# One decoder layer on eight cores: weights stored per load, each partition's row in one piece

## What was changed

The host cuts each weight matrix into the column blocks that the kernel loads, and stores each block as 128 rows, one per partition, with that partition's 16 (or 8) pieces behind each other. A load then reads one contiguous row of 32 KB (512 columns), 16 KB (256 columns or a branch weight) or 21 KB (key and indexer) for a partition. Key and indexer weights lie together and are one load with one semaphore; the value weights are the other, in a tile of their own. SyncE's wait ahead of x of tile 2, and TensorE's ahead of its first projection, are now on the joint load. All other loads keep their number, size, order and waits.

```diff
@@ -32,6 +32,11 @@
 
 R_INV, R_GK, R_GQ, R_GIK, R_BIK = (0, 24), (24, 152), (152, 280), (280, 344), (344, 408)
 NROWS = 408
+
+COLS512 = [("in", c) for c in (O_IQ, O_IQ + 512, O_BQ, O_BQ + 512, O_MQ, O_MQ + 512, O_MZ, O_MZ + 512, O_AV, O_AV + 512)]
+COLS512 += [("in", o + 512 * q) for o in (O_GM, O_GA) for q in range(4)] + [("out", 512 * q) for q in range(4)]
+COLS256 = [("in", o + 256 * q) for o in (O_BZ, O_AU, O_AZ) for q in range(4)] + [("in", O_GB + 256 * q) for q in range(8)] + [("mkv", 256 * q) for q in range(8)]
+BRANCH512 = [(w, 512 * q) for q in range(4) for w in "bma"]
 
 SCORE_UNIT = 2.0 ** -60
 
@@ -151,12 +156,11 @@
         self.xown = di("xown", [NOWN, D])
         self.pos_d = di("pos", [128, 32], I32)
         self.rows_d = di("rows", [128, NROWS])
-        self.w_in = di("w_in", [D, D_IN])
-        self.w_a = di("w_a", [1024, D])
-        self.w_b = di("w_b", [1024, D])
-        self.w_m = di("w_m", [1024, D])
-        self.w_out = di("w_out", [D, D])
-        self.w_mkv = di("w_mkv", [D, 2048])
+        self.w_kik = di("w_kik", [128, 16 * 336])
+        self.w_v = di("w_v", [128, 16 * 256])
+        self.w_512 = di("w_512", [len(COLS512), 128, 16 * 512])
+        self.w_256 = di("w_256", [len(COLS256), 128, 16 * 256])
+        self.w_branch = di("w_branch", [len(BRANCH512), 128, 8 * 512])
         self.memx = di("memx", [256, D])
         self.gbc_d = di("gbc", [128, D])
         self.gmem_d = di("gmembc", [128, D])
@@ -208,7 +212,8 @@
         xs_top = m.top
         self.xs = [m.tile(f"xs{i}", [D], BF16) for i in range(3)]
         self.gain = m.tile("gain", [D], F32)
-        self.wkv = m.tile("wkv", [16, 592], BF16)
+        self.wkik = m.tile("wkik", [16, 336], BF16)
+        self.wv = m.tile("wv", [16, 256], BF16)
         self.cos24 = m.tile("cos24", [32, 24], F32)
         self.sin24 = m.tile("sin24", [32, 24], F32)
         self.rt = [m.tile(f"rt{i}", [128], F32) for i in range(4)]
@@ -376,12 +381,11 @@
 
 
 
-    def pool_w(self, e, j, dram, col0, ncols, free):
+    def pool_w(self, e, j, col0, free):
 
         if free is not None:
             e.wait_ge(*self.PE.at(*free))
-        src = dram.rearrange("(c p) n -> p c n", p=128)[:, :, col0:col0 + ncols]
-        e.dma_start(out=self.wbuf[j % 2][:, :, 0:ncols], in_=src).then_inc(self.W[j % 2].mark("w", j), 16)
+        e.dma_start(out=self.wbuf[j % 2].rearrange("p c n -> p (c n)"), in_=self.w_512[COLS512.index(("in", col0))]).then_inc(self.W[j % 2].mark("w", j), 16)
 
 
 
@@ -424,9 +428,9 @@
         for t in range(32):
             if t == 2:
 
-                e.wait_ge(*self.WKV[1].at("ik"))
+                e.wait_ge(*self.WKV[0].at("k"))
             if t == 3:
-                e.wait_ge(*self.WKV[2].at("v"))
+                e.wait_ge(*self.WKV[1].at("v"))
             if t >= 4:
                 e.wait_ge(*self.DVE.at("k", "xs", t - 4))
             e.dma_start(out=self.x[t % 4], in_=self.xall[t * 128:(t + 1) * 128, :]).then_inc(self.X[t % 4].mark("k", t), 16)
@@ -444,10 +448,8 @@
         return self.xs[t % 3] if t < 32 else self.xs[2]
 
     def pool_wkv(self, e):
-        wv3 = self.w_in.rearrange("(c p) n -> p c n", p=128)
-        e.dma_start(out=self.wkv[:, :, 0:256], in_=wv3[:, :, O_BK:O_BK + 256]).then_inc(self.WKV[0].mark("k"), 16)
-        e.dma_start(out=self.wkv[:, :, 256:336], in_=wv3[:, :, O_IK:O_IK + 80]).then_inc(self.WKV[1].mark("ik"), 16)
-        e.dma_start(out=self.wkv[:, :, 336:592], in_=wv3[:, :, O_BV:O_BV + 256]).then_inc(self.WKV[2].mark("v"), 16)
+        e.dma_start(out=self.wkik.rearrange("p c n -> p (c n)"), in_=self.w_kik).then_inc(self.WKV[0].mark("k"), 16)
+        e.dma_start(out=self.wv.rearrange("p c n -> p (c n)"), in_=self.w_v).then_inc(self.WKV[1].mark("v"), 16)
 
     def pe_tr(self, e, t):
         e.wait_ge(*self.DVE.at("k", "xs", t))
@@ -471,15 +473,14 @@
                 self.pe_ktr(e, (t - 7) // 4)
             if t == 0:
                 e.wait_ge(*self.WKV[0].at("k"))
-                e.wait_ge(*self.WKV[1].at("ik"))
             e.wait_ge(*self.ACT.at("k", "hT", t))
             e.wait_ge(*self.DVE.at("k", "hT", t))
             h = self.h_of(t)
             n = 336 if self.own(t) else 320
-            self.pe_proj(e, ("k", "k", t), (self.DVE, "k", "ikn", t), lambda k: h[:, k, :], lambda k: self.wkv[:, k, 0:n], n=n)
+            self.pe_proj(e, ("k", "k", t), (self.DVE, "k", "ikn", t), lambda k: h[:, k, :], lambda k: self.wkik[:, k, 0:n], n=n)
             if t == 0:
-                e.wait_ge(*self.WKV[2].at("v"))
-            self.pe_proj(e, ("k", "v", t), (self.ACT, "k", "V", t), lambda k: h[:, k, :], lambda k: self.wkv[:, k, 336:592], n=256)
+                e.wait_ge(*self.WKV[1].at("v"))
+            self.pe_proj(e, ("k", "v", t), (self.ACT, "k", "V", t), lambda k: h[:, k, :], lambda k: self.wv[:, k, :], n=256)
 
     def pe_ktr(self, e, g):
         b, before = self.banks.take(("k", "ktr", g), (self.DVE, "k", "kT", g))
@@ -1044,10 +1045,9 @@
         else:
             e.wait_ge(*self.DVE.at("k", "xs", 31))
         kind, c = self.loads[q]
-        dram = self.w_mkv if kind in ("km", "vm") else self.w_in
         col0 = {"bz": O_BZ, "km": 0, "vm": 1024, "au": O_AU, "az": O_AZ, "gate": O_GB}[kind] + (c % 4 if kind == "bz" else c) * 256
-        src = dram.rearrange("(c p) n -> p c n", p=128)[:, :, col0:col0 + 256]
-        e.dma_start(out=self.wf[self.fill_slot(q)], in_=src).then_inc(self.WF[self.fill_slot(q)].mark(q), 16)
+        src = self.w_256[COLS256.index(("mkv" if kind in ("km", "vm") else "in", col0))]
+        e.dma_start(out=self.wf[self.fill_slot(q)].rearrange("p c n -> p (c n)"), in_=src).then_inc(self.WF[self.fill_slot(q)].mark(q), 16)
 
     def pe_fill(self, e, u, k):
         kind, (c, hs) = self.fill_kind(u), self.fill_where(u)
@@ -1382,26 +1382,26 @@
 
     def weights(self):
         w = {}
-        w["mq", 0] = (1, self.w_in, O_MQ, ("masked", 7))
-        w["mq", 1] = (0, self.w_in, O_MQ + 512, ("fill", self.NFILL - 1))
-        w["mz", 0] = (2, self.w_in, O_MZ, ("sum", 7, 63))
-        w["mz", 1] = (1, self.w_in, O_MZ + 512, ("mq", "raw", 3, 1))
-        w["av", 0] = (0, self.w_in, O_AV, ("mq", "raw", 7, 1))
-        w["av", 1] = (2, self.w_in, O_AV + 512, ("M", "z", 7))
+        w["mq", 0] = (1, "in", O_MQ, ("masked", 7))
+        w["mq", 1] = (0, "in", O_MQ + 512, ("fill", self.NFILL - 1))
+        w["mz", 0] = (2, "in", O_MZ, ("sum", 7, 63))
+        w["mz", 1] = (1, "in", O_MZ + 512, ("mq", "raw", 3, 1))
+        w["av", 0] = (0, "in", O_AV, ("mq", "raw", 7, 1))
+        w["av", 1] = (2, "in", O_AV + 512, ("M", "z", 7))
         for q in range(12):
             if q % 3:
                 free = (("M", "z", 15), ("A", "v", 7, 0))[q - 1] if q < 3 else ("y", 8 * (q - 3) + 7)
-                w["g", q] = (2 - q % 3, self.w_in, (O_GM, O_GA)[q % 3 - 1] + q // 3 * 512, free)
+                w["g", q] = (2 - q % 3, "in", (O_GM, O_GA)[q % 3 - 1] + q // 3 * 512, free)
         for q in range(4):
-            w["out", q] = ((3, 1, 0, 3)[q], self.w_out, q * 512, (None, ("y", 87), ("y", 95), ("out", 7))[q])
+            w["out", q] = ((3, 1, 0, 3)[q], "out", q * 512, (None, ("y", 87), ("y", 95), ("out", 7))[q])
         return w
 
     def pool_weight(self, e, *name):
-        slot, dram, col0, free = self.weights()[name]
+        slot, matrix, col0, free = self.weights()[name]
         if free is not None:
             e.wait_ge(*self.PE.at(*free))
-        src = dram.rearrange("(c p) n -> p c n", p=128)[:, :, col0:col0 + 512]
-        e.dma_start(out=self.wbuf_late[slot], in_=src).then_inc(self.WL[slot].mark(*name), 16)
+        src = self.w_512[COLS512.index((matrix, col0))]
+        e.dma_start(out=self.wbuf_late[slot].rearrange("p c n -> p (c n)"), in_=src).then_inc(self.WL[slot].mark(*name), 16)
 
     def w_buf(self, *name):
         return self.wbuf_late[self.weights()[name][0]]
@@ -1742,11 +1742,10 @@
         return qb, qb // 3, qb % 3, nn, slice(half * 512, (half + 1) * 512)
 
     def pool_wbr(self, e, q):
-        cs = slice(q // 3 * 512, (q // 3 + 1) * 512)
-        src = (self.w_b, self.w_m, self.w_a)[q % 3].rearrange("(c p) n -> p c n", p=128)[:, :, cs]
+        src = self.w_branch[BRANCH512.index(("bma"[q % 3], q // 3 * 512))]
         if q >= 2:
             e.wait_ge(*self.PE.at("y", 8 * (q - 2) + 7))
-        e.dma_start(out=self.wbr[q % 2], in_=src).then_inc(self.WB[q % 2].mark(q), 16)
+        e.dma_start(out=self.wbr[q % 2].rearrange("p c n -> p (c n)"), in_=src).then_inc(self.WB[q % 2].mark(q), 16)
 
     def pool_merge(self, e):
         for n in range(96):
@@ -1996,9 +1995,18 @@
     cols[:, C_EPS] = EPS
     rep = lambda v, n: np.ascontiguousarray(np.broadcast_to(f(v).reshape(1, -1), (128, n)))
     rows = np.concatenate([inv, f(k_norm_gain)[0], f(q_norm_gain)[0], f(idx_k_ln_gain)[0], f(idx_k_ln_bias)[0]])
+    w = {"in": f(w_in)[0], "out": f(w_out)[0], "mkv": f(w_mem_kv)[0], "b": f(w_branch_b)[0], "m": f(w_branch_m)[0], "a": f(w_branch_a)[0]}
+
```

(19 more changed lines are left out.)

## What the kernel has to compute

```python
h = rms_norm(x, norm_gain[l])
proj = h @ w_in[l]
(a_u, a_v, a_z, b_q, b_k, b_v, b_z, i_q, i_k, i_w,
 m_q, m_z, g_a, g_b, g_m) = jnp.split(proj, SPLIT_OFFSETS, axis=-1)
y_a = gmlp_branch(a_u, a_v, a_z, ...) @ w_branch_a[l]       # chunked spatial gating
y_b = dsa_branch(b_q, b_k, b_v, b_z, i_q, i_k, i_w, ...) @ w_branch_b[l]   # indexer, top 256 keys, attention
y_m = memory_branch(m_q, m_z, mem, ...) @ w_branch_m[l]     # cross-attention into memory
merged = sigmoid(g_a) * y_a + sigmoid(g_b) * y_b + sigmoid(g_m) * y_m
x = x + merged @ w_out[l]
```

## Baseline

| | before |
|---|---|
| time, median of 3 runs | 1831.47 us (1829.86 to 1833.91) |
| profiled execution, its own time | 1831.49 us |
| span of its slowest core (the profile) | 1829.9 us |
| TensorE matmul busy | 1675.9 us (92%) |
| VectorE busy | 908.5 us (50%) |
| ScalarE busy | 897.3 us (49%) |
| GpSimd busy | 391.5 us (21%) |
| mean granted TensorE clock of that core | 0.981 |
| GpSimd's DMA queue (q0) | 130416 packets, 94.87 MB, 38.0% of 16 engines |
| the queue of SyncE's and ScalarE's loads (q1) | 46144 packets, 67.36 MB, 12.4% |

### Profiler output for the unedited kernel

One profiled execution on the slowest core, in us unless ns is written; L12 is line 12 of the kernel. 1 busy time (PEld: TensorE's weight loads), 2 busy tenths in 40 slices (PEclk: granted clock), 3 DMA queues, 4 the chain that ended last, 5 costly groups with the idle time before them and its releaser, 6 DMA issues.

```text
span 1829.9 us, 30931 instructions; the slowest of 8 cores (1815.9 to 1829.9 us)
## 1 busy us (share of the span) xinstructions
PE 1675.9 (92%) x10064; PEld 834.3 (46%) x10064; DVE 908.5 (50%) x1406; ACT 897.3 (49%) x1533; POOL 391.5 (21%) x526
## 2 busy tenths in 40 slices
PE   3899999798999898989999988999699999999999
PEld 2777654334444343343355453344344444444444
DVE  3788543288997959599399202214821112121111
ACT  3888525577777787787776463564211010101000
POOL 0244554312100112110001010015422222222100
PEclk9999999999999999999999999999799999999999
DMA  9656885778922321313402826336175747466582
GB/s 190 217 201 193 185 127 93 109 106 118 131 35 35 47 30 30 52 27 52 64 13 33 144 80 94 47 47 104 17 121 70 116 70 115 69 127 115 102 192 75
DMA packets 181608, 173.66 MB, mean 95 GB/s; under 512 B 24272, under 2 KB 166864, under 8 KB 176848
## 3 DMA queue, kind: packets, MB, share of 16 engines
q0 software_dynamic: 130416, 94.87, 38.0%
q1 hardware_dynamic: 46144, 67.36, 12.4%
q10 hardware_dynamic: 4896, 9.46, 1.4%
HBM read 248.17 MB, written 18.35 MB: 146 GB/s over the span
## 4 chain that ended last, share of the span: by engine, by line
PE 76%; issue 7%; DVE 6%; DMA 5%; ACT 4%; POOL 1%; DVEq 0%; ACTq 0%; POOLq 0%; SPq 0%
PE ps L374 43%; PE ps L1068 13%; PE ps L1153 4%; PE ps L1255 3%; PE ps L1271 3%; PE ps L1257 3%; PE ps L1171 2%; DMA wkv<-w_in 2%; DMA wbr<-w_m 1%; DVE xs L607 1%; PE ps L461 1%; DVE junkb L1232 1%; ACT relu L1186 1%; ACT P L1289 1%; DMA wf<-w_in 1%
## 5 line engine op out<-in xcount | busy, mean ns | idle before, releaser
L1232 DVE TENSOR_SCALAR_CACHE_REDUCE junkb<-S,bis 128x512 uint8<-128x512 f32 (+7 forms) x160 | 417.0, 2606 | 0.0
L374 PE MATMUL ps<-hT,wl 128*128 128x512 bf16 x1536 | 352.0, 385 | 17.8 <-DVE mqT L1507 10.3
L1186 ACT ACTIVATE relu<-ps 128x1024 bf16<-128x1024 f32 x288 | 279.7, 1021 | 95.4 <-PE ps L1153 94.9
L1068 PE MATMUL ps<-hT,wf 128*128 128x512 bf16 x1280 | 310.3, 383 | 13.8 <-ACT relu L1186 5.3
L374 PEld LDWEIGHTS ps<-hT,wl 128*128 128x128 bf16 x1536 | 151.4, 99 | 205.2 <-issue 33.5
L1812 ACT ACTIVATE sg<-ps 128x512 f32<-128x512 f32 x64 | 38.2, 597 | 333.8 <-PE ps L374 333.8
L1068 PEld LDWEIGHTS ps<-hT,wf 128*128 128x128 bf16 x1280 | 111.6, 98 | 174.5 <-issue 79.4
L1839 DVE TENSOR_TENSOR sg<-ps,sg 128x512 f32<-128x512 f32 x64 | 44.2, 691 | 284.4 <-PE ps L374 281.4
L1289 ACT ACTIVATE P<-ps 128x512 bf16<-128x512 f32 x288 | 160.7, 605 | 9.7 <-PE ps L1271 0.2
L1255 PE MATMUL ps<-qb,kT 128*128 128x512 bf16 x288 | 109.1, 379 | 19.2 <-ACT P L1289 19.2
L1153 PE MATMUL ps<-ikT,iqb 64*128 64x512 bf16 x576 | 97.2, 409 | 24.3 <-issue 12.0
(11 more groups left out here) (200 smaller groups left out, 2057.5 us busy)
## 6 DMA issues: line engine op xcount, KB each, us to landing
x<-xall SPq DMA_DIRECT2D x32, 1024.0 KB, 5.0
wl<-w_in POOLq DMA_DIRECT2D x14, 2048.0 KB, 21.6
wf<-w_in POOLq DMA_DIRECT2D x24, 1024.0 KB, 10.2
wq<-w_in POOLq DMA_DIRECT2D x4, 2048.0 KB, 24.7
wf<-w_mkv POOLq DMA_DIRECT2D x8, 1024.0 KB, 10.3
wl<-w_out POOLq DMA_DIRECT2D x4, 2048.0 KB, 20.3
xo<-xown SPq DMA_DIRECT2D x32, 256.0 KB, 8.0
y<-ot ACTq DMA_DIRECT2D x32, 256.0 KB, 5.3
```

The lines of the kernel that those rows point to most:

```text
L374: i = e.matmul(self.bank(b)[:, 0:n], lhsT=lhs(k), rhs=rhs(k), start=(k == 0), stop=(k == kc - 1))
L1068: i = e.matmul(b, lhsT=w[:, k, wc:wc + 128], rhs=self.hT[:, k, hs], start=(k == 0), stop=(k == 15))
L1186: e.activation(out=self.relu_of(i, n), in_=self.psum[:, b0:b0 + 2, :], func=AF.Relu).then_inc(self.ACT.mark("relu", i, n), 1)
L1232: e.tensor_scalar(out=self.junkb[:, 0:nk], in0=Sv, scalar1=mid, scalar2=0.5 - TOPK, op0=ALU.is_ge, op1=ALU.add, accum_out=cnt).then_inc(DV ...
```

## Measured

The edit cost 2.2% of the run time.

The change makes the kernel slower: the ratio of the times after and before is 1.0224, with a 95% interval of 1.0182 to 1.0267. The two undisturbed runs took 1871.57 and 1875.09 us, against 1829.86 to 1833.91 before; in two more (2023.98 and 2063.98 us) one die had a granted clock of 0.83 to 0.89, and runs like these are left out of every ratio and range here. The profiled execution took 1875.09 us, and its slowest core (core 1) spans 1873.5 us.

The account below looks back on a forecast made before the run. TensorE was taken to bound nearly the whole kernel, with almost all weight loads hidden. From 1831.5 us, 4 us at the start and 1 of the 3.4 us for the branch weight gave 1826.5 us, range 1813 to 1837.

Parts of the forecast that it names:

- The other loads have slack, so the change can pay only at the start: Whole kernel: loads matter only where one ends a chain wait, the start; elsewhere TensorE's weight waits are 3.4 and 0.3 us.
- the other direction: Gate rows read back: long weight pieces delay them; half of VectorE's 19.1 us doubling gives about 1841 us; slower, chance 0.17.
- Four microseconds are gained at the start: Start: value weights, landing 33.1 us after issue, and x for tile 3 behind them come earlier, worth 4 us.
- Longer pieces leave the loads within some per cent: Weight loads: time follows bytes, not piece count (2048 KB 21.6 us, 1024 KB 10.2 us), so they stay within some per cent.
- Joining the indexer load to the key load frees 2 to 6 us: Start: joining the 320 KB indexer load in 2048 short pieces frees 2 to 6 us DMA time, shifting the value weights' landing.

## Review

### Why the prediction was wrong

The kernel was forecast to get faster by 5 us (1826.5 us, at most 1837), and it got slower by 2.24% (1.82 to 2.67), about 41 us.

**The main cause is the length of a weight piece.** The DMA engines serve the queues in turn, one piece each. A piece of a weight load now takes an engine 1.23 us where it took 0.098 us (medians of the packet records, 512-column loads), and everything short that stands beside a weight load waits that long for each of its own pieces. With the new layout, the new tiles and the joint load all kept, and only the pieces cut short again by a gap between them, the kernel took 1828 to 1834 us, a ratio of 1.0001 (0.9991 to 1.0011).

**That the turns are by piece is shown twice.** When the gate rows went in twice as many pieces of half the size, the longest wait for their store rose from about 10 us to 15.5 to 20.6 us for the same bytes; beside short weight pieces the same doubling left it at 5 to 7 us and the time at a ratio of 1.0002. (Beside long weight pieces that kernel's ratio was 1.0318, but a lower granted clock on the slowest cores is mixed into it.) And in the packet records of the changed kernel, core 1, from 1466 to 1472 us, three stretches of 2 us hold 18 weight pieces of 16 KB and 18 gate pieces of 1 KB, then 18 and 21, then 19 and 19, and 93 of the 95 gate pieces up to 1476 us have a weight piece start right at their end. A 128 KB transfer has 128 pieces, 8 for each of the 16 engines, so beside such a load it takes about 8 x 1.23 = 10 us, and the longest waits for gate rows were 9.3 to 12.0 us on the eight cores. The Trainium skill, "DMA: Bandwidth & Descriptors", section "Queues, rings and completion order", says that each engine goes round the queues that have work and changes only at a packet's end, a packet being typically some 9 to 17 descriptors. The trace agrees with the turns; for these two queues a turn was one piece.

**"The other loads have slack, so the change can pay only at the start": right of the weights, wrong as a bound on the effect.** The prediction looked for what a faster weight load would release. It did name the other direction, long pieces that hold back the short transfers, but gave it 1841 us, and slower a chance of 0.17. Two things in that failed. It counted only VectorE's wait for the gate rows in the merge, and doubled half of its 19.1 us; that wait rose to 60.2 us on the slowest core (6.6 to 19.1 us over the cores before, 39.9 to 66.3 after), and almost nothing of it reached the end: in means over the eight cores the beginning of the memory branch was 33.9 us late and the last stage 33.7. And it put at nothing the places where the chain does hang on a short transfer: the constants at the start, and ScalarE's store of gate rows during attention.

**"Four microseconds are gained at the start": the sign was wrong.** This was the main term of the forecast: the value weights, and the load of x behind them, should come earlier. They did: the value weights landed earlier, 24.4 us after their issue in place of 33.1. But the last constants, 26 KB behind x and 204 KB of others in SyncE's queue, shared the engines with these weights, and the last of them landed 24.9 us after their issue in place of 12.1. ScalarE can't start without them: its first activation waited 27.5 us in place of 14.6, and the first stage ended 13.7 us late (core 1). With long pieces in the two first loads alone the kernel took 1.0067 times as long, about 12 us.

**Behind the start the loss is about 30 us.** With short pieces in the two first loads and long ones in all others the ratio was 1.0165 (1.0117 to 1.0213). On core 1 the largest single part that the profile shows is where a 1 MB and a 2 MB weight load are issued together in attention: two waits of ScalarE for a store, 7.2 and 10.7 us, stopped TensorE for 9.5 us, and from within the second stop on it was granted 0.51 of its clock for 10 us. Such stretches are a part of the loss of their own: on that core the same matmuls took 8.8 us longer in all. By marks on all eight cores 20.4 us are lost between the first stage and the memory branch, and none behind it. How these split further was not measured.

**"Longer pieces leave the loads within some per cent": wrong in size.** The 2048 KB loads went from 21.6 to 16.5 us, 24% less, and the 1024 KB ones from 10.2 to 9.4, 8% less. The argument was that both kinds had 2048 pieces and yet took time by their bytes. But their pieces differed in size, so that equal number rules no cost per piece out, and the packet records show a cost beside the bytes: 0.060 us for 512 B written, 0.098 for 1 KB, 0.324 for 4 KB, 1.227 for 16 KB, so 0.060 us per 512 B falls to 0.038. The gain was real, and nothing of it shows in the time: in the kernel before, TensorE waited 9.9 us for weights in all. The Trainium skill, "Perfetto Trace Analysis", section "What "DMA-bound" means", says that large descriptors are what matters where a kernel is bound on its DMA engines. This kernel isn't, with TensorE busy for 92% of the span before: its weight queue came down from 38.0% to 28.4% of the engines' time, and it took 41 us longer.

**"Joining the indexer load to the key load frees 2 to 6 us": no gain to be seen.** With short pieces and the joint load the value weights landed 35.4 us into the kernel in place of 37.5, on the slowest core of each, and the time was the same within 0.1%.

### What to carry to other kernels

Before making the pieces of a background load longer, list the short transfers that run beside it and that some engine waits for: here each of their pieces cost one piece of the background load, so 128 rows over 16 engines wait for 8 of them. Then look at which of these waits reach the end: those at the start and in attention did, those in the merge hardly did. Where loads are already hidden, as here, long pieces only took turns from others; that they pay where the loads themselves are waited for was not tried. If both are needed, keep the pieces near 1 KB while short transfers are under way, or give the short transfers fewer pieces (which was not tried here).

### What the runs showed of the hardware that was not expected

- The delay of a short transfer goes by pieces on both sides. Beside weight pieces of 1.23 us the longest wait for 128 KB was about 10 us in 128 pieces and up to 21.7 us in 256; beside pieces of 0.098 us doubling them left the longest wait at 4.2 us for the read back and 6.9 for the store, and the time as it was (1.0002, 0.9974 to 1.0031).
- Three queues take turns in the same way. At the start of the changed kernel, from 8 to 14 us on core 1, stretches of 2 us hold 18 to 22 weight pieces of 10.5 KB, 18 to 22 of SyncE's short constants (1.6 KB) and 19 or 20 of ScalarE's load (8 KB): a 1.6 KB piece waits for 18.5 KB of others.
- A piece of a load that turns float32 into bfloat16 takes 0.173 us for 2 KB written and 0.625 us for 8 KB; from 2 KB on the rate changes little, and most of the gain (0.060 to 0.043 us per 512 B) is there by then. Even 4 KB pieces (0.324 us) cost the kernel 0.64%.
- GpSimd's issue of a load got shorter with fewer pieces, 0.53 to 0.60 us for a load by 512 or 256 columns in place of 1.14 to 1.30; nothing in the time shows it.
